# Conditioning products of a hybrid diffusion step: from two columns of the array to its four column groups

## The chip, the cores and the metric

The kernel runs on one core of one Trainium2 chip. The metric is the time of one execution in device microseconds (us). The core has TensorE (matmuls, PE in the profile, its weight loads PEld), VectorE (DVE), ScalarE (ACT), GpSimd (POOL) and SyncE (SP, which here only issues DMAs). Times in the traces count from the start of the span.

## The reference, cut to what matters

Two layers of one trunk are run for 128 context tokens and 512 latent tokens. Each layer shifts, scales and gates its two sub-layers with six vectors of 1024 numbers per conditioning vector. There are two conditioning vectors: the learned `c_ctx` for the context tokens and `c` for the latent ones.

```python
def ada_modulation(cond, w, b):
    m = jax.nn.silu(cond) @ w + b
    return jnp.split(m[:, None, :], 6, axis=-1)
...
    sh_a, sc_a, g_a, sh_f, sc_f, g_f = ada_modulation(c, p['w_ada'], p['b_ada'])
    h = rms_norm(x, p['norm_gain'][0]) * (1.0 + sc_a) + sh_a
...
    x = x + g_a * mix
    h = rms_norm(x, p['norm_gain'][1]) * (1.0 + sc_f) + sh_f
    return x + g_f * peer_ffn(h, p['peer_wq'], p['peer_subkeys'], p['peer_u'], p['peer_v'])
```

`w` is 1024 x 6144 in fp32 (24 MB per layer), and only two rows are multiplied with it. The rest of a layer is a token mixer (an mLSTM, a windowed attention, a differential attention) and a retrieval over 16384 small experts, which takes most of the time and isn't touched.

## The kernel before

Every engine runs its own program, written out by hand; semaphores order them. TensorE writes to eight PSUM banks: four `vbank`, emptied by DVE, and four `sbank`, emptied by ACT. `V.open` and `S.open` wait until the bank written four products ago is empty; `V.close` and `S.close` tell the reader. An fp32 matmul shows as two records of PE, each with its own weight load.

The conditioning product stands in two places of each layer.

*The head* (lines 531 to 547 on PE). The first 2048 of the 6144 columns come in four slices of 512 columns (2 MB each), through three buffers `wslot`: SP loads a slice into a buffer when the slice three before it has been read (`load`, line 1888 on). Per slice PE makes 8 matmuls (line 535), one for each 128 of the 1024 inputs: stationary is `conds`, 128 x 2 (silu of the two conditioning vectors, computed by ACT at line 1643), moving are 512 columns of the slice. The result is 2 x 512. DVE adds the bias, which lies on both partitions, and stores it in `ada` (2 x 2048; it shows as L961, the line of a helper). Then 16 PE transposes (line 546) turn the two rows of `ada` into columns, 128 numbers on 128 partitions, and the normalised input can be modulated. On SP the order of layer 0 is: slices 0 and 1, constants, x, then the vectors (`rows`, `bada`, `ngain`, `mstate`, counted by `vectors_in`; lines 1914 to 1917), slices 2 and 3, the copy of x to memory (1922), the input weights (1929). In layer 1 slices 0 to 2 come first, ahead of the vectors. DVE waits for `vectors_in`, PE doesn't.

*The late chunks* (`late_chunk`, lines 738 to 745). The other 4096 columns are computed inside the mLSTM stage, whose ten units PE, DVE and ACT work through in turn; the first eight units take two chunks of 256 columns each, one after the unit's transposes (L762) and one at the unit's end. A chunk's 1 MB goes to one of two buffers `WA`; SP issues it (L1947, its bias L1949) when the chunk two before it has been multiplied. Per chunk PE makes 8 matmuls (line 743, stationary 128 x 2, moving 128 x 256) and a ninth that adds the bias (line 744, one row of ones by one row of bias). ACT copies the 2 x 256 result to `late_row` (L1747). In a unit PE does, in this order: transposes (L762), even chunk, products with the turned weights (L752), products with the state (L727), state update (L774), key products of the unit after next (L727), odd chunk.

After the stage a barrier, then 16 transposes of late rows (line 789) and 8 matmuls (line 796) that copy a late row to all partitions: stationary is a constant 2 x 128 block that picks one of the two rows, moving is 2 x 512 of `late_row`; ACT copies these to `GB` (L1758). Then PE waits for DVE's mixer output and transposes it (L808).

Of the kernel before, what the change touches and what calls it, by code (L numbers as in the profile page):

```python
# [9 lines left out]
ALU = mybir.AluOpType  # L10
ACT = mybir.ActivationFunctionType
AX_X = mybir.AxisListType.X

P = 128
D = 1024
KD = D // P
# [25 lines left out]
ADA_CHUNK = 256  # L42


C_ID, C_TRIF, C_TRIB, C_ONE, C_MF, C_MB = 0, 128, 256, 384, 512, 640
# [3 lines left out]
C_SEL = 2176  # L49
# [27 lines left out]
A_P, A_WR, A_MIX = 14616, 27496, 39784  # L77
# [120 lines left out]
def hybrid_step(nc, io):  # L198
    with ExitStack() as ctx:
        def sb(name, shape, dt=F32):  # L200
            return ctx.enter_context(nc.sbuf_tensor(name, shape, dt))

        def sem(name):
            return ctx.enter_context(nc.semaphore(name))

        base = -(-nc.sbuf_base // 32) * 32
        AR = sb("AR", [P, ARENA])
# [11 lines left out]
        HT = AR[:, A_HT:A_HT + KD * N]  # L219
        ROWS = AR[:, A_ROWS:A_ROWS + N_ROWS]  # L220
        GB = sb("GB", [P, 2, 2, D])
        CON = sb("CON", [P, N_CONST])
        SM = sb("SM", [P, 1400])
        vbank = [ctx.enter_context(nc.psum_tensor(f"vbank{i}", [P, 512], F32)) for i in range(4)]
# [3 lines left out]
        small_at = [0]  # L228

        def small(n, dt=F32):  # L230
            a = small_at[0]
            small_at[0] += n
            assert small_at[0] <= 1400
            return SM[:, a:a + n]

        cond = small(16).rearrange("p (k c) -> p k c", c=2)
        conds = small(16).rearrange("p (k c) -> p k c", c=2)
        ngain = small(16).rearrange("p (w k) -> p w k", w=2)
# [26 lines left out]
        PR = AR[:, A_P:A_P + NT * IN_COLS].rearrange("p (t c) -> p t c", t=NT)  # L265
        ada = AR[0:2, A_P:A_P + 2 * D]
        bada = AR[0:2, A_P + 2 * D:A_P + 4 * D]
        MIX = AR[:, A_MIX:A_MIX + NT * D].rearrange("p (t c) -> p t c", t=NT)


        n = KD * IN_W
# [36 lines left out]
        WA = [HT[:, i * KD * ADA_CHUNK:(i + 1) * KD * ADA_CHUNK].rearrange("p (k n) -> p k n", k=KD) for i in range(2)]  # L308
        BA = [HT[0:1, 4096 + i * ADA_CHUNK:4096 + (i + 1) * ADA_CHUNK] for i in range(2)]

        def late_row(vec, a, n):

            at = (vec - 2) * D + a
            t, c = 1 + at // 1536, BQ + at % 1536
            return PR[0:2, t, c:c + n]
        cm = AR[:, A_X:A_X + NT * D].rearrange("p (d t h s) -> p d t h s", d=2, t=NT, h=4)
# [57 lines left out]
        cond_in = sem("cond_in")  # L374
        cond_ready = sem("cond_ready")
        ada_rows = sem("ada_rows")
        chunk_in = [sem(f"chunk_in{i}") for i in range(2)]
# [81 lines left out]
        def _(pe):  # L459
# [64 lines left out]

            pe.wait_ge(cond_ready, 1)

            for layer in range(DEPTH):
# [3 lines left out]
                for n in range(ADA_FIRST):  # L531
                    w = next_slice().rearrange("p (k n) -> p k n", k=KD)
                    ps = V.open(pe)
                    for k in range(KD):
                        ins = pe.matmul(ps[0:2, :], conds[:, k, :], w[:, k, :], start=(k == 0), stop=(k == KD - 1))
                    V.close(ins)
                    slice_done(V)
                ada_t.next(pe)
                if layer == 0:
                    pe.wait_ge(setup_in, 16 * 3)  # L540

                ps = V.open(pe)
                for v in range(2):
                    for k in range(KD):
                        a = v * D + k * P
                        ins = pe.transpose(ps[:, (v * KD + k) * 2:(v * KD + k) * 2 + 2], ada[:, a:a + P], ident[0:2, 0:2])
                V.close(ins)
# [190 lines left out]
                def late_chunk(i):  # L738

                    ac_t[i % 2].next(pe)  # L740
                    ps = S.open(pe)[0:2, 0:ADA_CHUNK]
                    for k in range(KD):
                        pe.matmul(ps, conds[:, k, :], WA[i % 2][:, k, :], start=(k == 0), stop=False)  # L743
                    S.close(pe.matmul(ps, ones[0:1, 0:2], BA[i % 2], start=False, stop=True))
                    chunk_read[-1].append(S.filled.n)
# [41 lines left out]
                for v in range(2):  # L787
                    for k in range(KD):
                        ins = pe.transpose(ps[:, (v * KD + k) * 2:(v * KD + k) * 2 + 2], late_row(3 + v, k * P, P),
                                           ident[0:2, 0:2])  # L790
                V.close(ins)
                for vec in (2, 5):
                    for c in range(2):
                        for half in range(2):
                            ps = S.open(pe)
                            S.close(pe.matmul(ps[:, :], CON[0:2, C_SEL + c * P:C_SEL + (c + 1) * P],
                                              late_row(vec, half * 512, 512), start=True, stop=True))
# [145 lines left out]
        def _(v):  # L943
# [16 lines left out]
            def tt(out, a, b, op):  # L960
                return v.tensor_tensor(out, a, b, op)  # L961
# [20 lines left out]

            v.wait_ge(setup_in, 16 * 3)

            for layer in range(DEPTH):
# [11 lines left out]
                for n in range(ADA_FIRST):  # L997
                    ps = V.take(v)
                    V.give(tt(ada[:, n * 512:(n + 1) * 512], ps[0:2, :], bada[:, n * 512:(n + 1) * 512], ALU.add))
                v.drain().then_inc(ada_rows, 1)  # L1000
# [594 lines left out]
        def _(a):  # L1595
# [46 lines left out]
            a.wait_ge(cond_in, 16)  # L1642
            a.activation(conds[:, :, :], cond[:, :, :], ACT.Silu).then_inc(cond_ready, 1)
            a.wait_ge(setup_in, 16 * 3)
            for layer in range(DEPTH):
# [95 lines left out]
                for u in range(len(au)):  # L1741
                    ps = S.take(a)
                    S.give(a.activation(pt[:, u % 2], ps[:, :].rearrange("p (h s) -> p h s", h=4), ACT.Copy))
                    for i in (2 * u, 2 * u + 1):
                        if i < 16:
                            ps = S.take(a)
                            S.give(a.activation(late_row(2 + i // 4, i % 4 * ADA_CHUNK, ADA_CHUNK), ps[0:2, 0:ADA_CHUNK],  # L1747
                                                ACT.Copy))
# [93 lines left out]
        def _(g):  # L1842

            uh = Tally(u_high)
            v_rows = io["v"].rearrange("l b p c -> (l b p) c")
            places = io["hidden"].rearrange("b p (t o) -> (b p t) o", o=1)
# [36 lines left out]
        def _(sp):  # L1883
# [15 lines left out]
            for layer in range(DEPTH):  # L1899
# [14 lines left out]
                sp.dma_start(ROWS[:, :], io["rows"][layer:layer + 1, :].broadcast_to([P, N_ROWS])).then_inc(vectors_in, 16)  # L1914
                sp.dma_start(bada, io["b_ada"][layer:layer + 1, 0:2 * D].broadcast_to([2, 2 * D])).then_inc(vectors_in, 16)
                sp.dma_start(ngain[:, :, :], io["ngain"][layer]).then_inc(vectors_in, 16)
# [183 lines left out]
```

## Time and profile before

| | us |
|---|---|
| median of 3 runs | 4971.42 (4969.86 to 4991.88) |
| the profiled execution, its time | 4987.61 |
| the profiled execution, its span | 4985.8 |
| PE busy in the span | 4813.5 (97%) |
| DVE busy | 2865.0 (57%) |
| ACT busy | 1622.3 (33%) |
| POOL busy | 1217.8 (24%) |
| mean granted TensorE clock, share of full | 0.971 |

In a timeline row stand the start, the length, engine, line, operation, output<-inputs, shapes and count of merged instructions, and in brackets the idle time of the engine before it and what ended it. A PE shape such as 128*2 128x256 is rows*columns of the stationary operand, then the moving one. In a row of a table by stretches stand for each engine the busy time and in brackets its instructions, then the granted clock as a share of 2.4 GHz (0.50 is 1.2 GHz), the busy share of the DMA engines and GB/s.

### The profile page before, as it was taken

What the parts mean: (1) busy time and instruction counts of PE and PEld (TensorE: products, weight loads), DVE (VectorE), ACT (ScalarE), POOL (GpSimd) and SP (SyncE); (2) the same over time, 40 slices, a digit from 0 to 9 for tenths busy, and PEclk for the clock granted to TensorE, in tenths of its full rate; (3) what the DMA queues carried; (4) which work ended last, traced back from release to release, by engine and by line L of the source; (5) the groups of instructions that cost most, each with busy time, mean ns of one, the idle gap of its engine ahead of it and who ended that gap; (6) DMA issues with size and microseconds to landing.
All of it is one profiled execution on the core that took longest, in us unless ns stands there. A gap on an engine that the chain in (4) does not pass through costs nothing.

```text
span 4985.8 us, 72118 instructions
## 1 busy us (share of the span) xinstructions
PE 4813.5 (97%) x27814; PEld 4189.6 (84%) x27814; DVE 2865.0 (57%) x7096; ACT 1622.3 (33%) x2558; POOL 1217.8 (24%) x772
## 2 busy tenths in 40 slices
PE   8899899999999999999988998999999999999998
PEld 5875499999999988888858744999999999888887
DVE  3763317874555247777647733188555552577776
ACT  2351222334444322222223502223344443322222
POOL 0000002332222357322100000033322223673221
PEclk9979899999999999999999898999999999999999
DMA  4104203333443478888631042033334443888885
GB/s 186 45 1 137 118 34 108 119 122 134 166 163 129 171 272 298 301 293 295 215 156 45 2 158 96 35 122 120 120 130 165 165 162 143 298 290 300 296 296 199
DMA packets 306630, 823.09 MB, mean 165 GB/s; under 512 B 32361, under 2 KB 133257, under 8 KB 298377
## 3 DMA queue, kind: packets, MB, share of 16 engines
q1 hardware_dynamic: 222220, 535.56, 30.9%
q0 software_dynamic: 45056, 134.38, 7.8%
q10 hardware_dynamic: 39168, 151.01, 7.8%
q8 instruction: 76, 1.25, 0.1%
q14 instruction: 110, 0.89, 0.1%
HBM read 655.68 MB, written 165.15 MB: 165 GB/s over the span
## 4 chain that ended last, share of the span: by engine, by line
PE 91%; DVE 4%; ACT 2%; DVEq 1%; DMA 1%; issue 1%; SPq 0%; POOL 0%; ACTq 0%
PE sbank L509 12%; PE sbank L510 12%; PE sbank L511 12%; PE sbank L915 5%; PE sbank L918 5%; PE sbank L921 5%; PE vbank L915 5%; PE vbank L921 5%; PE vbank L918 5%; PE sbank L896 5%; PE vbank L817 3%; DVE AR L961 3%; PE sbank L743 2%; PE sbank L836 1%; PE vbank L643 1%; PE sbank L840 1%
## 5 line engine op out<-in xcount | busy, mean ns | idle before, releaser
L1866 POOL TENSOR_TENSOR UL<-AR,UH 128x1024 fp32r<-128x1024 f32 x256 | 624.6, 2440 | 2950.1 <-ACT UH L1628 2950.1
L509 PE MATMUL sbank<-HTH,UH 128*128 128x320 f32 x4096 | 1273.6, 311 | 15.0 <-POOL UL L1866 15.0
L510 PE MATMUL sbank<-HTL,UH 128*128 128x320 f32 x4096 | 1267.7, 309 | 0.0
L511 PE MATMUL sbank<-HTH,UL 128*128 128x320 f32 x4096 | 1267.5, 309 | 0.0
L509 PEld LDWEIGHTS sbank<-HTH,UH 128*128 128x128 f32 x4096 | 771.0, 188 | 15.4 <-issue 15.4
L510 PEld LDWEIGHTS sbank<-HTL,UH 128*128 128x128 f32 x4096 | 771.0, 188 | 0.0
L511 PEld LDWEIGHTS sbank<-HTH,UL 128*128 128x128 f32 x4096 | 770.5, 188 | 0.0
L1531 DVE TENSOR_SCALAR AR<-CON,AR 128x128 f32<-128x128 f32 x1024 | 323.6, 316 | 569.2 <-PE sbank L896 568.9
L1638 ACT ACTIVATE AR<-sbank 128x320 f32<-128x320 f32 x512 | 224.5, 439 | 1162.9 <-PE sbank L511 1162.8
L1829 ACT ACTIVATE VH<-AR 128x1024 fp32r<-128x1024 f32 x256 | 271.5, 1061 | 961.7 <-PE vbank L921 960.9
L1860 POOL DMA_INDIRECT AR<-in_v,AR x256 | 342.5, 1338 | 667.1 <-DVE AR L1424 627.8
L961 DVE TENSOR_TENSOR AR<-AR 128x512 f32<-128x512 f32 (+6 forms) x486 | 359.8, 746 | 232.1 <-DMA AR<-hidden 188.8
L1532 DVE TENSOR_SCALAR AR<-CON,AR 128x128 f32<-128x128 f32 x1024 | 460.7, 450 | 0.0
L961 DVE TENSOR_TENSOR HWL<-AR,HWH 128x512 fp32r<-128x512 f32 x256 | 177.4, 693 | 345.6 <-ACT HWH L1836 344.4
L1424 DVE SCALAR_TENSOR_TENSOR AR<-AR 128x1024 f32<-128x1024 f32 x254 | 326.3, 1285 | 28.1 <-DMA AR<-in_v,AR 4.9
L961 DVE TENSOR_TENSOR VL<-AR,VH 128x1024 fp32r<-128x1024 f32 x256 | 312.1, 1219 | 32.3 <-ACT VH L1829 32.3
L915 PE MATMUL sbank<-VH,HWH 128*128 128x512 f32 x1024 | 317.3, 391 | 9.5 <-DVE HWL L961 9.5
L918 PE MATMUL sbank<-VL,HWH 128*128 128x512 f32 x1024 | 317.0, 391 | 0.0
L921 PE MATMUL sbank<-VH,HWL 128*128 128x512 f32 x1024 | 317.0, 391 | 0.0
L915 PE MATMUL vbank<-VH,HWH 128*128 128x512 f32 x1024 | 315.4, 389 | 0.0
L918 PE MATMUL vbank<-VL,HWH 128*128 128x512 f32 x1024 | 315.2, 389 | 0.0
L921 PE MATMUL vbank<-VH,HWL 128*128 128x512 f32 x1024 | 315.2, 389 | 0.0
(236 smaller groups left out, 7237.0 us busy)
## 6 DMA issues: line engine op xcount, KB each, us to landing
AR<-in_u SPq DMA_DIRECT2D x256, 512.0 KB, 3.2
AR<-in_v SPq DMA_DIRECT2D x256, 512.0 KB, 4.9
hidden<-AR ACTq DMA_DIRECT2D x256, 320.0 KB, 2.2
gates<-AR ACTq DMA_DIRECT2D x16, 4096.0 KB, 12.4
AR<-gates SPq DMA_DIRECT2D x64, 1024.0 KB, 8.5
AR<-hidden SPq DMA_DIRECT2D x256, 256.0 KB, 5.3
AR<-in_w_ada SPq DMA_DIRECT2D x32, 1024.0 KB
AR<-in_w_in SPq DMA_DIRECT2D x14, 1472.0 KB, 6.4
```

What stands on the lines that cost most here:

```text
L509: pe.matmul(ps, UH[:, b, k, :], HTH[:, k, cols], start=(k == 0), stop=False)
L510: pe.matmul(ps, UH[:, b, k, :], HTL[:, k, cols], start=False, stop=False)
L511: ins = pe.matmul(ps, UL[:, b, k, :], HTH[:, k, cols], start=False, stop=(k == KD - 1))
L915: pe.matmul(banks[2 * t + ch][:, :], HWH[:, b, rows], VH[:, b, ch * 512:(ch + 1) * 512], start=first, stop=False)
L918: pe.matmul(banks[2 * t + ch][:, :], HWH[:, b, rows], VL[:, b, ch * 512:(ch + 1) * 512], start=False, stop=False)
L921: ins = pe.matmul(banks[2 * t + ch][:, :], HWL[:, b, rows], VH[:, b, ch * 512:(ch + 1) * 512], start=False, stop=last)
L961: return v.tensor_tensor(out, a, b, op)
L1424: ins = v.scalar_tensor_tensor(ACC, VG[n % NV], hw0[:, n:n + 1], ACC, ALU.mult, ALU.add)
L1531: v.tensor_scalar(OH[:, k % 4, q, 1, :], iota, IGT[1][:, tok:tok + 1], None, ALU.is_equal)
L1532: ins = v.tensor_scalar(OH[:, k % 4, q, 0, :], iota, IGT[0][:, tok:tok + 1], IGT[2][:, tok:tok + 1], ALU.is_equal, ALU.mult)
L1860: g.indirect_dma_start(VG[n % NV], None, v_rows, bass.IndirectOffsetOnAxis(ap=eidx[:, n:n + 1], axis=0))\
L1866: g.tensor_tensor(UL[:, b % 2, :, :], UR[b % 2], UH[:, b % 2, :, :].bitcast(F32), ALU.subtract)\
```

## The change

The stationary operand becomes `CW`, 128 x 32 per 128 inputs: the two conditioning columns and 30 columns of zeros (POOL clears `CW` once at the start, ACT writes the silu into its first two columns). The 8 matmuls of a product go to four column groups of the array, two to each: matmul 4i+j goes to group j and writes partitions 32j to 32j+31 of the bank. So the sum over the 1024 inputs stands in four partial rows per conditioning vector, at partitions 0, 32, 64, 96 and 1, 33, 65, 97. The bias is added by a ninth matmul from partition 32 into partitions 0 to 31, in the head too, where DVE now only copies. Rows are stored as 128 partitions instead of 2. Whoever turned or spread the rows now multiplies with `sel32`, 128 x 32, which adds the four partial rows up: the transposes become matmuls with the row block (128 x 128) as stationary and two columns of `sel32` as moving operand, and the spreading matmuls take a column of `sel32`, repeated 128 times, as stationary one. DVE makes `sel32` once, from the identity. PE waits for the constants, `sel32` and `vectors_in` before its first conditioning product, and in layer 1 for the vectors of that layer.

```diff
+            def conditioned(ps, w, bias):
+
+                for i in range(2):
+                    for j in range(4):
+                        pe.matmul(ps[32 * j:32 * j + 32], CW[:, 4 * i + j, :], w[:, 4 * i + j, :], start=(i == 0),
+                                  stop=(i == 1 and j > 0), tile_position=(0, 32 * j))
+                return pe.matmul(ps[0:32], both, bias, start=False, stop=True, tile_position=(32, 0))
...
                 for n in range(ADA_FIRST):
                     w = next_slice().rearrange("p (k n) -> p k n", k=KD)
-                    ps = V.open(pe)
-                    for k in range(KD):
-                        ins = pe.matmul(ps[0:2, :], conds[:, k, :], w[:, k, :], start=(k == 0), stop=(k == KD - 1))
-                    V.close(ins)
+                    if n == 0:
+                        pe.wait_ge(vectors_in, 64 * (layer + 1))
+                        pe.wait_ge(setup_in, 16 * 3)
+                    V.close(conditioned(V.open(pe), w, bada[:, n * 512:(n + 1) * 512]))
                     slice_done(V)
...
-                        ins = pe.transpose(ps[:, (v * KD + k) * 2:(v * KD + k) * 2 + 2], ada[:, a:a + P], ident[0:2, 0:2])
+                        ins = pe.matmul(ps[:, (v * KD + k) * 2:(v * KD + k) * 2 + 2], ada[:, a:a + P], sel32[:, 0:2],
+                                        start=True, stop=True)
...
                     ac_t[i % 2].next(pe)
-                    ps = S.open(pe)[0:2, 0:ADA_CHUNK]
-                    for k in range(KD):
-                        pe.matmul(ps, conds[:, k, :], WA[i % 2][:, k, :], start=(k == 0), stop=False)
-                    S.close(pe.matmul(ps, ones[0:1, 0:2], BA[i % 2], start=False, stop=True))
+                    S.close(conditioned(S.open(pe)[:, 0:ADA_CHUNK], WA[i % 2], BA[i % 2]))
...
-                        ins = pe.transpose(ps[:, (v * KD + k) * 2:(v * KD + k) * 2 + 2], late_row(3 + v, k * P, P),
-                                           ident[0:2, 0:2])
+                        ins = pe.matmul(ps[:, (v * KD + k) * 2:(v * KD + k) * 2 + 2], late_row(3 + v, k * P, P),
+                                        sel32[:, 0:2], start=True, stop=True)
...
-                            S.close(pe.matmul(ps[:, :], CON[0:2, C_SEL + c * P:C_SEL + (c + 1) * P],
+                            S.close(pe.matmul(ps[:, :], sel32[:, c:c + 1].broadcast_to([P, P]),
                                               late_row(vec, half * 512, 512), start=True, stop=True))
...
             v.wait_ge(setup_in, 16 * 3)
+            v.tensor_reduce(sel32, ident.rearrange("p (j c) -> p c j", c=32), AX_X, ALU.add).then_inc(sel_ready, 1)
...
-                    V.give(tt(ada[:, n * 512:(n + 1) * 512], ps[0:2, :], bada[:, n * 512:(n + 1) * 512], ALU.add))
+                    V.give(v.tensor_copy(ada[:, n * 512:(n + 1) * 512], ps[:, :]))
```

## Rows read from the trace of the kernel before

**Rows 1.** The profile's page: busy time of engines; shares of the longest chain by engine.

```profile
PE 4813.5 (97%) x27814; PEld 4189.6 (84%) x27814; DVE 2865.0 (57%) x7096; ACT 1622.3 (33%) x2558; POOL 1217.8 (24%) x772
...
PE 91%; DVE 4%; ACT 2%; DVEq 1%; DMA 1%; issue 1%; SPq 0%; POOL 0%; ACTq 0%
```

**Rows 2.** Instructions by line: count, duration ns min/median/max, first and last start.

```profile
L743 PE MATMUL sbank<-AR,SM x512: 377/379/634, 392.8 to 2970.6; 128*2 128x256 f32 x171
```

**Rows 3.** Timeline of one mLSTM unit with its two chunks, PE.

```profile
404.32 0.66 PE L762 MATMUL sbank<-CON,AR 128*128 128x128 f32 x4
...
408.98 1.10 PE L752 MATMUL vbank<-AR 128*128 128x65 f32 x8
410.01 0.67 PE L727 MATMUL vbank<-AR 64*128 64x65 f32 x8
...
412.87 3.62 PE L743 MATMUL sbank<-AR,SM 128*2 128x256 f32 x16
...
416.94 0.66 PE L762 MATMUL sbank<-CON,AR 128*128 128x128 f32 x4
```

**Rows 4.** Timeline of the first chunk and of a later issue.

```profile
386.54 0.65 SPq L1947 DMA_DIRECT2D AR<-in_w_ada  x1
...
392.81 5.11 PE L743 MATMUL sbank<-AR,SM 128*2 128x256 f32 x16 [2.66 <-DMA AR<-in_b_ada]
...
409.08 0.55 SPq L1947 DMA_DIRECT2D AR<-in_w_ada  x1
```

**Rows 5.** Table by stretches, while that later chunk is in flight.

```profile
413.00:413.50 0.50, 0.50 (x3) 0.17 (x2) 0.44 (x2) 0.00 (x0) 0.00 (x0) 1.00 1.07 381
```

**Rows 6.** Timeline, PE: four records of 512 columns, in one and two row groups.

```profile
2528.76 1.88 PE L535 MATMUL vbank<-AR,SM 128*2 128x512 f32 x4
...
366.62 1.13 PE L666 MATMUL vbank<-AR 32*128 32x512 f32 x4
```

**Rows 7.** Timeline of the head of layer 0.

```profile
9.37 15.96 PE L535 MATMUL vbank<-AR,SM 128*2 128x512 f32 x32 [9.37 <-DMA AR<-in_w_ada]
...
12.49 6.34 SPq L1893 DMA_DIRECT2D AR<-in_w_ada  x2
...
29.85 1.28 DVE L961 TENSOR_TENSOR AR<-vbank,AR 2x512 f32<-2x512 f32 x2 [29.85 <-DMA SM<-in_state_m]
...
34.39 15.41 PE L535 MATMUL vbank<-AR,SM 128*2 128x512 f32 x32 [9.05 <-DMA AR<-in_w_ada]
...
50.61 1.15 PE L546 MATMUL vbank<-CON,AR 2*128 2x2 f32 x16 [0.82 <-DVEq L1000]
```

**Rows 8.** Timeline of the head of layer 1.

```profile
2492.49 1.29 SPq L1893 DMA_DIRECT2D AR<-in_w_ada  x3
...
2500.78 29.86 PE L535 MATMUL vbank<-AR,SM 128*2 128x512 f32 x64 [8.32 <-issue]
...
2517.18 1.28 DVE L961 TENSOR_TENSOR AR<-vbank,AR 2x512 f32<-2x512 f32 x2 [17.82 <-DMA SM<-in_state_m]
...
2531.45 1.14 PE L546 MATMUL vbank<-CON,AR 2*128 2x2 f32 x16 [0.82 <-DVEq L1000]
```

**Rows 9.** Timeline after the mLSTM stage: second spreading products, last copy, next transposes.

```profile
518.24 7.19 PE L796 MATMUL sbank<-AR,CON 2*128 2x512 f32 x8 [3.94 <-ACT GB L1758]
...
525.47 0.60 ACT L1758 ACTIVATE GB<-sbank 128x512 f32<-128x512 f32 x1 [1.11 <-PE sbank L796]
...
528.69 6.38 PE L808 MATMUL sbank<-CON,AR 128*128 128x128 f32 x40 [3.25 <-DVEq L1389]
```

**Rows 10.** Table by stretches of one granted clock: first chunk, other chunks, attention.

```profile
392.80:395.90 3.10, 3.09 (x8) 0.97 (x9) 0.00 (x0) 0.00 (x0) 0.00 (x0) 0.51 0.72 241
395.90:501.70 105.80, 101.32 (x582) 52.83 (x579) 36.88 (x129) 11.36 (x25) 0.00 (x0) 1.00 0.46 141
...
242.30:300.30 58.00, 56.75 (x224) 37.50 (x223) 33.73 (x157) 28.24 (x93) 0.00 (x0) 0.50 0.00 1
```

**Rows 11.** Timeline of the attention at the lower clock, PE.

```profile
279.06 2.08 PE L666 MATMUL vbank<-AR 32*128 32x512 f32 x4
```

More of the change, by code:

```diff
@@ L221, in hybrid_step @@
         GB = sb("GB", [P, 2, 2, D])
+        CW = sb("CW", [P, KD, 32])
         CON = sb("CON", [P, N_CONST])
-        SM = sb("SM", [P, 1400])
+        SM = sb("SM", [P, 1440])
         vbank = [ctx.enter_context(nc.psum_tensor(f"vbank{i}", [P, 512], F32)) for i in range(4)]
@@ L232, in small @@
             small_at[0] += n
-            assert small_at[0] <= 1400
+            assert small_at[0] <= 1440
             return SM[:, a:a + n]
         cond = small(16).rearrange("p (k c) -> p k c", c=2)
-        conds = small(16).rearrange("p (k c) -> p k c", c=2)
+        sel32 = small(32)
         ngain = small(16).rearrange("p (w k) -> p w k", w=2)
@@ L265, in hybrid_step @@
         PR = AR[:, A_P:A_P + NT * IN_COLS].rearrange("p (t c) -> p t c", t=NT)
-        ada = AR[0:2, A_P:A_P + 2 * D]
-        bada = AR[0:2, A_P + 2 * D:A_P + 4 * D]
+        ada = AR[:, A_P:A_P + 2 * D]
+        bada = AR[32:33, A_P + 2 * D:A_P + 4 * D]
+        both = CON[32:33, C_TRIB + 31:C_TRIB + 63]
         MIX = AR[:, A_MIX:A_MIX + NT * D].rearrange("p (t c) -> p t c", t=NT)
@@ L308, in hybrid_step @@
         WA = [HT[:, i * KD * ADA_CHUNK:(i + 1) * KD * ADA_CHUNK].rearrange("p (k n) -> p k n", k=KD) for i in range(2)]
-        BA = [HT[0:1, 4096 + i * ADA_CHUNK:4096 + (i + 1) * ADA_CHUNK] for i in range(2)]
+        BA = [HT[32:33, 4096 + i * ADA_CHUNK:4096 + (i + 1) * ADA_CHUNK] for i in range(2)]
         def late_row(vec, a, n):
@@ L314, in late_row @@
             t, c = 1 + at // 1536, BQ + at % 1536
-            return PR[0:2, t, c:c + n]
+            return PR[:, t, c:c + n]
         cm = AR[:, A_X:A_X + NT * D].rearrange("p (d t h s) -> p d t h s", d=2, t=NT, h=4)
@@ L375, in hybrid_step @@
         cond_ready = sem("cond_ready")
+        pad_ready = sem("pad_ready")
+        sel_ready = sem("sel_ready")
         ada_rows = sem("ada_rows")
@@ L525, in _ @@
             pe.wait_ge(cond_ready, 1)
+            pe.wait_ge(sel_ready, 1)
+            def conditioned(ps, w, bias):
[4 more added lines that the diff above has]
+                return pe.matmul(ps[0:32], both, bias, start=False, stop=True, tile_position=(32, 0))
             for layer in range(DEPTH):
@@ L532, in _ @@
                     w = next_slice().rearrange("p (k n) -> p k n", k=KD)
-                    ps = V.open(pe)
-                    for k in range(KD):
-                        ins = pe.matmul(ps[0:2, :], conds[:, k, :], w[:, k, :], start=(k == 0), stop=(k == KD - 1))
-                    V.close(ins)
+                    if n == 0:
+                        pe.wait_ge(vectors_in, 64 * (layer + 1))
+                        pe.wait_ge(setup_in, 16 * 3)
+                    V.close(conditioned(V.open(pe), w, bada[:, n * 512:(n + 1) * 512]))
                     slice_done(V)
                 ada_t.next(pe)
-                if layer == 0:
-                    pe.wait_ge(setup_in, 16 * 3)
                 ps = V.open(pe)
@@ L1642, in _ @@
             a.wait_ge(cond_in, 16)
-            a.activation(conds[:, :, :], cond[:, :, :], ACT.Silu).then_inc(cond_ready, 1)
+            a.wait_ge(pad_ready, 1)
+            a.activation(CW[:, :, 0:2], cond[:, :, :], ACT.Silu).then_inc(cond_ready, 1)
             a.wait_ge(setup_in, 16 * 3)
@@ L1746, in _ @@
                             ps = S.take(a)
-                            S.give(a.activation(late_row(2 + i // 4, i % 4 * ADA_CHUNK, ADA_CHUNK), ps[0:2, 0:ADA_CHUNK],
+                            S.give(a.activation(late_row(2 + i // 4, i % 4 * ADA_CHUNK, ADA_CHUNK), ps[:, 0:ADA_CHUNK],
                                                 ACT.Copy))
@@ L1844, in _ @@
             uh = Tally(u_high)
+            g.memset(CW[:, :, :], 0.0).then_inc(pad_ready, 1)
             v_rows = io["v"].rearrange("l b p c -> (l b p) c")
@@ L1914, in _ @@
                 sp.dma_start(ROWS[:, :], io["rows"][layer:layer + 1, :].broadcast_to([P, N_ROWS])).then_inc(vectors_in, 16)
-                sp.dma_start(bada, io["b_ada"][layer:layer + 1, 0:2 * D].broadcast_to([2, 2 * D])).then_inc(vectors_in, 16)
+                sp.dma_start(bada, io["b_ada"][layer:layer + 1, 0:2 * D]).then_inc(vectors_in, 16)
                 sp.dma_start(ngain[:, :, :], io["ngain"][layer]).then_inc(vectors_in, 16)
```

## Prediction

> **What bounds the kernel now.** I read the page first: PE is busy 97% of the span and the longest chain is PE for 91% [rows 1]. So work taken off PE shows in the time unless something else is late at that place. The retrieval, which takes most of PE's time, isn't touched; what is, stands in two places per layer, and each has to be read from its own stretch. By lines, the late chunks have 512 records of L743 [rows 2], 16 for each of 32 chunks. The timeline of a unit shows what one costs: 4.07 us from its first record to the next instruction of PE (412.87 to 416.94), and a unit with its two chunks takes 12.62 us (404.32 to 416.94) [rows 3], PE hardly idle. In the heads I looked at what PE waits for: in layer 0 it waits for slices (9.05 us before 34.39), in layer 1 it is busy throughout, and in both the vectors land late, at 29.85 and 2517.18, after PE has begun [rows 7, 8].
>
> **The product itself.** The 16 records of a chunk span 3.62 us, the last of them 0.38 long [rows 2, 3], so they stand (3.62 - 0.38)/15 = 0.216 us apart. 16 x 0.216 = 3.46, two records of the bias 0.43, and 4.07 - 3.89 = 0.18 is left for the two changes of the array's shape. The change puts the 16 records on four column groups. No row shows column groups. The bounds are 16 rounds as now, 4.07 us, and 4 rounds. The nearest rows are row groups of 32 and 64: eight records of 65 columns take 1.10 us on the whole array and 0.67 on two row groups [rows 3]; four of 512 columns take 1.88 and 1.13 [rows 6]. With 0.43 per round, 1.88 is 4 rounds + 0.16, and 1.13 is 2 rounds + 0.27: two groups run side by side entirely, for 0.11 us more. If four column groups do the same, a chunk takes 4 x 0.216 + 0.43 + 0.18 + 0.11 = 1.58 us. I take 1.7, near that end, since the rows show groups that share the time fully, with 0.1 for going from two groups to four. Weight loads of 32 columns instead of 2 run beside matmuls as those of L743 do now.
>
> A rule of the Trainium skill speaks against it (TensorE: Matmul & The Clock Gate, Part 3, "What overlaps and what doesn't"): weight loads run beside a matmul in flight only if the row group differs, and matmuls keep the program's order. Four column groups share all rows, and by that rule they would overlap little (that is the second case below). The trace disagrees for row groups: L727 issues all four records of one row group ahead of the other's, in strict order at most one of eight rounds would be saved (0.11 of 1.10 us), and the row has 0.67 [rows 3]. For column groups no run here shows it. The same page measures three column groups at 2.38 times; an estimate from that, 3.17 times for four, gives a chunk of 1.8 us and a sum of about -69.
>
> **The units.** PE's work per unit would be 12.62 - 2 x (4.07 - 1.7) = 7.88 us. What is late next is the load of the chunk. The first lands 6.27 us after its issue (386.54 to 392.81) [rows 4]. A buffer's round is: product 1.7, issue 0.1 us after its end (408.98 to 409.08) [rows 3, 4], landing 6.1 (a little under 6.27, whose issue shared the queue with the next): 7.9 us. Both limits meet. The two buffers' transfers now overlap for part of their time; together they need 2 MB in 7.9 us, 265 GB/s, and one alone already reaches 381 [rows 5], so I add nothing. DVE has 36.9 us of work in the 105.8 us of the chunks, about 4.4 per unit [rows 10], and ACT less; they stay hidden. So a unit takes 7.9 instead of 12.62: 4.7 x 8 units x 2 layers = 75.4 us gained. Bounds: 1.58 and a landing of 5.6 give 7.64 per unit, -80; 4.07 gives nothing.
>
> **The heads.** A product of 512 columns costs 4 x 0.43 + 0.86 (bias, on PE now) + 0.29 = 2.87, I take 3.0, against some 7 of now (29.86 for four, with a slow start) [rows 8]. But the bias makes PE wait for the vectors before its first product. Queued behind that wait is all of PE, and behind PE is SP: slice 3 shares a buffer with slice 0 and is issued when slice 0 has been read. In layer 0 PE starts at 29.85 instead of 9.37, at the lower clock at first (the rows start so now: 3.1 us at 0.51 before the first chunk [rows 10]), which costs some 1.7. Slice 0 ends at 34.55, slices 1 and 2 (landed by 34.39 [rows 7]) at 40.6. Slice 3 is issued at 34.6 instead of 18.8 (12.49 + 6.34) and lands 8.3 us later, as slice 0 of layer 1 does (2492.49 to 2500.78 [rows 8]): 42.9, its product ends at 45.9, against 49.80 (34.39 + 15.41). In layer 1 PE starts at 2517.2 instead of 2500.78; three slices end at 2527.9; slice 3 is issued at 2521.9, lands at 2530.2, ends at 2533.2 against 2530.64. So the heads win 3.9 and lose 2.6 us. SP's copy of x and the input weights queue behind slice 3; the weights waited for the last slice anyway, and the normalisation and its transposes cover what the copy takes from their load (a few us if not). The vectors' bias load shrinks from two rows to one, and DVE copies where it added, both at no cost.
>
> Then the selection: 16 matmuls with 128 x 128 stationary make 32 records; eight such records took 1.10 [rows 3], so 3.8 us instead of 1.15 [rows 7], on the path: +2.6 in each layer (at the lower clock 7.0, by 2.08 to 1.13 for the same four records [rows 6, 11]: +5.8, the upper bound; no less than +0). The heads together: -3.9 + 2.6 + 2 x 2.6 = +3.9 us.
>
> **After the stage.** The late selection runs at the lower clock, 7.0 us instead of about 2: 5 later. It is covered: PE waited 3.94 us for ACT before the second four spreading products [rows 9], so these slip by 1.3, and ACT's last copy, which ends at 526.07, may slip to 528.69, where PE waits for DVE [rows 9]. Cost 0; uncovered it would be 5 per layer. Spreading matmuls, copies by ACT from 128 partitions instead of 2, POOL's clearing and DVE's making of `sel32` once: same lengths or out of the way, 0.
>
> **The sum.** -75.4 + 3.9 = -71.5 us. The profiled execution, 4985.8 us of span and 4987.61 in all, would come to some 4916. It lies 16.2 above the median of the runs shown, 4971.42, inside their spread of 22; nothing in the sum depends on that, so the sum goes to the median: 4900 us.
>
> **The rivals.**
> *Half the overlap.* An fp32 matmul is two records on the same group, and if records keep their order, a group can start only beside the second record of the one before: 9 rounds instead of 16. A chunk takes 9 x 0.216 + 0.43 + 0.29 = 2.66 and a unit 9.8, -45 in all; a slice takes 5.0, the heads end at 51.5 and 2539 instead of 49.8 and 2530.64, with the selections +15. 4941 us. For it: it is how a queue in order would do it. Against it: the two row groups of rows 3.
> *No overlap.* The change then doesn't do what it says. Chunks gain nothing (+3 us in all for the shape changes), and the late start in the heads bites: four slices of 8.0 us end at 63.5 and 2551, with the selections +39. 5013 us. For it: no row shows column groups, and four of them read every partition at four places at once. Against it: the row groups.
> *The clock stays low in the units.* This ends on the slower side by one mechanism. Now long runs of L743 stand at the start, and after 3.1 us of them the clock is full for the 105.8 us of the stage [rows 10]. With the change these runs are a third as long, and short matmuls fill most of a unit. Attention, made of such, ran 58 us at half clock with PE busy for 56.75 of them [rows 10]. At half clock the rest of a unit (4.48) takes about 8.1 (by 2.08 to 1.13) and its chunks 6.3: 14.4 instead of 12.62, +1.8 where the forecast has -4.7. It decides from 69% of the stage on: 16 x (1.8 x 0.69 - 4.7 x 0.31) + 3.9 = 0. All of the stage: 5003 us. Against it: the first product still streams for some 3 us at that clock, as the one that raised it.
>
> **How the numbers follow.** Forecast, full overlap at full clock: 0.60, 4900, by its bounds and the scatter of runs 4878 to 4925. Half: 0.16, 4941. Low clock for part of the stage: 0.06, between 4925 and 4985; for nearly all of it: 0.07, 5003. No overlap: 0.08, 5013. Left over: 0.03. The range 4878 to 4965 takes in the forecast, half the overlap with its own spread, and a short low clock. About 0.5% (25 us) is what a measurement of this kernel can tell from no change. Faster: 0.60 + 0.13 of half + 0.03 = 0.76. Same: 0.11, the rest of half and of part-low, and some of the left. Slower: 0.07 + 0.08 less what falls inside 0.5% = 0.13.
>
> **What would show it.** In the timeline of a unit, the 16 records of a chunk should span about 1.0 us instead of 3.62, with records of four groups starting within 0.1 us of each other; the unit should repeat every 7.9 us, with PE's waits before chunks on the load, below 1 us. Chunk spans of 2 us mean half the overlap, 3.5 none. PE's first product should start at 29.9 and 2517.2, and the last one of the heads end near 45.9 and 2533. The table by clock should show full clock soon after the first chunk. I'm wrong if loads of two chunks in flight slow each other well past 6.3 us, or if the units' gain comes back as waits for DVE after the stage.

## The result and the profile after

The changed kernel takes 4944.36 us (median; 4939.74 to 4960.57) against 4973.32 (4969.66 to 4992.65) of the kernel before, run beside it: a ratio of 0.9939, 95% interval 0.9925 to 0.9953. That is 29 us less where 71.5 were forecast. The profiled execution has a span of 4950.6 us (before 4985.8) and a mean granted clock of 0.962 (before 0.971).

Lines of the changed kernel: product L536, its bias L538, selection in the head L557, late selection L798, spreading L805; a unit's transposes L771, products with the turned weights L761, with the state and the key products L739, state update L783; chunk load L1959; mixer transposes L817.

The page after: PE's busy time and the longest chain, as in [rows 1].

```profile
PE 4743.7 (96%) x27894; PEld 4190.6 (85%) x27894; DVE 2865.1 (58%) x7097; ACT 1620.7 (33%) x2558; POOL 1221.1 (25%) x773
...
PE 90%; DVE 4%; DMA 2%; ACT 2%; DVEq 1%; issue 1%; SPq 0%; POOL 0%; ACTq 0%
```

PE's busy time fell by 69.8 us, about what the sum promised for the time. The span fell by 35.2: half of what PE no longer does came back as idle time. Where the forecast was missed, the landmarks of the two traces tell. The input product is PE's first product on the modulated input (L564 before, L576 after), the last output product the last matmul of the retrieval, and the eight units run from the transposes of the first unit to those of the ninth:

| stretch | before | after | change | forecast |
|---|---|---|---|---|
| start to input product, layer 0 | 62.35 | 65.46 | +3.1 | -1.3 |
| last output product of layer 0 to input product, layer 1 | 51.1 | 63.0 | +11.9 | +5.2 |
| eight units, layer 0 (first transposes to ninth) | 104.6 | 81.9 | -22.7 | -37.7 |
| eight units, layer 1 | 104.5 | 83.1 | -21.4 | -37.7 |
| sum | | | -29.1 | -71.5 |

The two ends of the units in layer 0, before and after:

```profile
389.03 1.12 PE L762 MATMUL sbank<-CON,AR 128*128 128x128 f32 x4 [1.20 <-DVEq L1315]
...
493.59 0.66 PE L762 MATMUL sbank<-CON,AR 128*128 128x128 f32 x4
```

```profile
398.49 1.11 PE L771 MATMUL sbank<-CON,AR 128*128 128x128 f32 x4 [1.20 <-DVEq L1325]
...
480.40 0.66 PE L771 MATMUL sbank<-CON,AR 128*128 128x128 f32 x4
```

The stretch from the input product to the first unit (attention above all), which isn't touched, is 6.3 us longer in layer 0 and 10.5 shorter in layer 1. That and 2.0 us elsewhere make the two profiled executions 35 apart and not 29. Over the eleven traces of this case this stretch takes 311 to 335 us, so the landmarks of one execution are trusted here only for the stretch that they bound.

Timeline of PE in the units of layer 0, as in [rows 3]: one unit at full clock from 423.46 on, a fall of the clock at 428.9, and a wait for a load at 452.36.

```profile
422.87 0.66 PE L771 MATMUL sbank<-CON,AR 128*128 128x128 f32 x4
423.46 1.07 PE L536 MATMUL sbank<-AR,CW 128*32 128x256 f32 x16
424.46 0.61 PE L538 MATMUL sbank<-AR,CON 1*32 1x256 f32 x2
425.00 1.11 PE L761 MATMUL vbank<-AR 128*128 128x65 f32 x8
...
428.76 1.13 PE L739 MATMUL vbank<-AR 64*128 64x128 f32 x4 [0.76 <-DVE AR L970]
429.82 1.93 PE L536 MATMUL sbank<-AR,CW 128*32 128x256 f32 x16
...
441.61 0.66 PE L771 MATMUL sbank<-CON,AR 128*128 128x128 f32 x4
...
449.55 0.66 PE L771 MATMUL sbank<-CON,AR 128*128 128x128 f32 x4
452.36 1.58 PE L536 MATMUL sbank<-AR,CW 128*32 128x256 f32 x16 [2.15 <-DMA AR<-in_b_ada]
453.87 1.05 PE L538 MATMUL sbank<-AR,CON 1*32 1x256 f32 x2
454.86 1.97 PE L761 MATMUL vbank<-AR 128*128 128x65 f32 x8
```

The 16 records of a chunk span 1.07 us where they spanned 3.62, and the next work starts 1.54 us after the first record (423.46 to 425.00) where it started after 4.07. At half clock the same records span 1.93. A unit at full clock, with only 0.30 us of waiting for a load, is 441.61 to 449.55: 7.94 us. Then a load is late (named by the bias, which is issued right behind its chunk), PE stands 2.15 us, and what follows runs at half clock.

SP's issues of chunks around that wait, as the last row of [rows 4]:

```profile
441.70 0.55 SPq L1959 DMA_DIRECT2D AR<-in_w_ada  x1
...
444.21 0.55 SPq L1959 DMA_DIRECT2D AR<-in_w_ada  x1
```

The load issued at 444.21 has landed when PE starts at 452.36: 8.15 us. It was issued 2.5 us behind the other one. The trace's semaphore updates give the landings of all loads. Before, those of the units landed after 5.9 to 6.4 us throughout, issued 4.6 us or more apart; only the second of each layer's opening pair, issued 1.2 us behind the first, took 7.9. After, five loads were issued 2.1 to 2.5 us behind another one and landed after 8.1 to 8.5 us. In two of these pairs, both in layer 1, the first load was late too, after 7.3 and 7.7 us, and it was the one that PE waited for:

```profile
2866.35 0.55 SPq L1959 DMA_DIRECT2D AR<-in_w_ada  x1
...
2868.48 0.55 SPq L1959 DMA_DIRECT2D AR<-in_w_ada  x1
...
2873.69 1.94 PE L536 MATMUL sbank<-AR,CW 128*32 128x256 f32 x16 [1.35 <-DMA AR<-in_b_ada]
```

Stretches of one granted clock in the units, layer 0, as in [rows 10], and the stretch in which the head of layer 1 begins:

```profile
398.20:422.10 23.90, 20.80 (x126) 11.74 (x126) 7.95 (x27) 2.34 (x5) 0.00 (x0) 0.50 0.69 216
422.10:428.90 6.80, 6.04 (x57) 3.79 (x50) 2.36 (x10) 1.36 (x3) 0.00 (x0) 1.00 0.61 186
428.90:435.70 6.80, 6.80 (x43) 2.90 (x44) 2.19 (x8) 0.98 (x2) 0.00 (x0) 0.50 0.56 168
435.70:452.80 17.10, 14.11 (x128) 8.94 (x131) 7.96 (x28) 2.73 (x6) 0.00 (x0) 1.00 0.80 252
452.80:466.40 13.60, 13.60 (x82) 7.25 (x74) 4.03 (x14) 1.36 (x3) 0.00 (x0) 0.50 0.51 158
...
2480.30:2511.00 30.70, 8.85 (x34) 1.45 (x34) 5.26 (x8) 6.88 (x12) 0.00 (x0) 0.50 0.72 291
```

Before, the clock was low for 6.8 us at the start of the units and then full to their end; after, 44.0 of 81.9 us are at half clock in layer 0 and 37.5 of 83.1 in layer 1.

Timeline of the head of layer 0, as in [rows 7]:

```profile
29.56 3.57 PE L536 MATMUL vbank<-AR,CW 128*32 128x512 f32 x16 [29.56 <-DMA SM<-in_state_m]
...
34.03 1.92 PE L536 MATMUL vbank<-AR,CW 128*32 128x512 f32 x16
...
34.13 0.33 SPq L1905 DMA_DIRECT2D AR<-in_w_ada  x1
...
43.80 3.27 PE L536 MATMUL vbank<-AR,CW 128*32 128x512 f32 x16 [4.05 <-DMA AR<-in_w_ada]
...
48.88 5.99 PE L557 MATMUL vbank<-SM,AR 128*128 128x2 f32 x32 [0.83 <-DVEq L1010]
```

And of layer 1, as in [rows 8]:

```profile
2477.98 1.28 SPq L1905 DMA_DIRECT2D AR<-in_w_ada  x3
...
2502.15 3.64 PE L536 MATMUL vbank<-AR,CW 128*32 128x512 f32 x16 [24.20 <-issue]
...
2507.66 0.33 SPq L1905 DMA_DIRECT2D AR<-in_w_ada  x1
...
2517.24 3.12 PE L536 MATMUL vbank<-AR,CW 128*32 128x512 f32 x16 [2.27 <-DMA AR<-in_w_ada]
2520.29 1.91 PE L538 MATMUL vbank<-AR,CON 1*32 1x512 f32 x2
...
2523.02 6.99 PE L557 MATMUL vbank<-SM,AR 128*128 128x2 f32 x32 [0.83 <-DVEq L1010]
```

A slice takes 1.92 us plus bias at full clock and 3.6 plus bias at half. In layer 1 PE stands idle for 24.2 us, the clock falls at 2480.3, and the first slice and most of the second run at half of it, the last one too, and the selection: 6.99 us, against 5.99 in layer 0 (part at full) and 1.15 for the transposes of before.

After the stage, as in [rows 9]:

```profile
492.38 6.99 PE L798 MATMUL vbank<-SM,AR 128*128 128x2 f32 x32 [3.98 <-DVEq L966]
499.23 9.68 PE L805 MATMUL sbank<-AR,SM 128*128 128x512 f32 x16
...
515.66 7.19 PE L817 MATMUL sbank<-CON,AR 128*128 128x128 f32 x40 [6.75 <-DVEq L1399]
```

The late selection takes 6.99 us. The mixer transposes wait for DVE as before and start 23.3 us after the start of the late selection (492.4 to 515.7), as they did (505.4 to 528.7): it cost nothing.

### The profile page after: what moved, and what is told of

Its sections match the earlier page's. It is cut to its first block, busy times and chain, and to the rows that moved or that the text cites. A ratio compares the mean times of both kernels' runs of the same rounds, so it can differ in the third digit from the quotient of the medians.

```text
span 4950.6 us, 72283 instructions
## 1 busy us (share of the span) xinstructions
PE 4743.7 (96%) x27894; PEld 4190.6 (85%) x27894; DVE 2865.1 (58%) x7097; ACT 1620.7 (33%) x2558; POOL 1221.1 (25%) x773
## 4 chain that ended last, share of the span: by engine, by line
PE 90%; DVE 4%; DMA 2%; ACT 2%; DVEq 1%; issue 1%; SPq 0%; POOL 0%; ACTq 0%
PE sbank L514 12%; PE sbank L513 12%; PE sbank L515 12%; PE sbank L924 5%; PE sbank L927 5%; PE sbank L930 5%; PE vbank L930 5%; PE vbank L927 5%; PE vbank L924 5%; PE sbank L905 5%; PE vbank L826 3%; DVE AR L970 2%; PE sbank L845 1%; PE vbank L655 1%; DMA AR<-in_b_ada 1%; PE sbank L849 1%
```

## Experiments

Two theories of the missing 43 us stood at the beginning. The first, L: loads of two chunks in flight slow each other, PE waits about 2 us, and each wait lets the clock fall. The rival, C: the stage now consists of short matmuls, and the clock falls whether PE waits for a load or not. A third question was what the heads cost by themselves. The first four kernels ran on one chip (before: 4976.89 us), the next three on a second (4971.51), the last two on a third (4981.63).

| kernel | median, us | ratio to before | 95% interval | input product, layer 0; head, layer 1 | eight units, layer 0; 1 |
|---|---|---|---|---|---|
| units only | 4936.10 | 0.9925 | 0.9909 to 0.9942 | 62.2; 51.1 | 88.2; 88.9 |
| heads only | 4991.57 | 1.0022 | 0.9997 to 1.0047 | 66.8; 63.2 | 104.5; 108.9 |
| whole chunks | 4906.85 | 0.9861 | 0.9844 to 0.9877 | 65.8; 61.3 | 67.8; 69.6 |
| no loads | 4912.87 | 0.9887 | 0.9862 to 0.9913 | 67.4; 61.9 | 66.3; 73.4 |
| old product, late load | 5042.57 | 1.0138 | 1.0116 to 1.0160 | 64.4; 50.9 | 136.5; 135.2 |
| units, whole chunks | 4919.14 | 0.9889 | 0.9868 to 0.9911 | 64.1; 51.0 | 73.3; 67.3 |
| before, whole chunks | 4985.87 | 1.0021 | 1.0001 to 1.0040 | 62.9; 51.0 | 107.3; 106.9 |
| whole chunks, again | 4912.29 | 0.9869 | 0.9854 to 0.9885 | 66.4; 62.0 | 73.8; 69.2 |
| units, whole chunks, again | 4914.24 | 0.9862 | 0.9844 to 0.9880 | 64.3; 51.0 | 85.8; 80.4 |

The landmarks are those of each kernel's profiled execution.

**Units only and heads only.** In the first the heads are those of before, the late chunks those of the change; the second is the other way round.

```diff
-                    if n == 0:
-                        pe.wait_ge(vectors_in, 64 * (layer + 1))
-                        pe.wait_ge(setup_in, 16 * 3)
-                    V.close(conditioned(V.open(pe), w, bada[:, n * 512:(n + 1) * 512]))
+                    ps = V.open(pe)
+                    for k in range(KD):
+                        ins = pe.matmul(ps[0:2, :], CW[:, k, 0:2], w[:, k, :], start=(k == 0), stop=(k == KD - 1))
+                    V.close(ins)
```

> Late chunks of the change, heads of the kernel before (two columns, bias added by DVE, no wait of PE for the vectors). In the profiles of before and after the start of the input product moved by +3.1 us in layer 0 and by +11.7 in layer 1 (against the end of layer 0), the mLSTM stage by -22.5 and -21.2. If the heads' loss is the change's own (late start, late fourth slice, selection at half clock), it goes away: 4944 - 15 = 4929 us, input product of layer 0 back at 62.3. If what stands in the heads was the scatter of the clock, the time stays at 4944.

```diff
-                    S.close(conditioned(S.open(pe)[:, 0:ADA_CHUNK], WA[i % 2], BA[i % 2]))
+                    ps = S.open(pe)[0:2, 0:ADA_CHUNK]
+                    for k in range(KD):
+                        pe.matmul(ps, CW[:, k, 0:2], WA[i % 2][:, k, :], start=(k == 0), stop=False)
+                    S.close(pe.matmul(ps, ones[0:1, 0:2], BA[i % 2], start=False, stop=True))
```

> Heads of the change, late chunks, late selection and spreading as before. By the steps read from the profiles the heads cost 3.1 + 11.7 us and nothing else moves: 4973 + 15 = 4988 us, mLSTM stage at 104.6 us with full clock. If the heads' loss was scatter: 4973. If the parts don't add up (a gain of the units that is lost because of the heads), e1 and this one together differ from -29 us.

Units only: 40.8 us below the kernel before. Heads only: 14.7 above it. Together -26.1, against the change's -29: the parts add up within the intervals. The time of heads only doesn't show a loss by itself, since its interval takes in no change at all (-1.5 to +23 us). The landmarks do: in all five traces with the heads of the change the two head stretches are 13.6 to 16.5 us longer than before. Some of that may come back right behind the head of layer 1: the untouched stretch there takes 311.2 to 313.4 us in these five traces and 314.8 to 334.6 in the six with the heads of before. No run shows why. The units only were expected at 4929 and came out at 4936. Their heads are those of before, to 0.2 us, but their units take 88.2 and 88.9 us, 6 more in each layer than in the change, with half clock for 55.7 and 56.2 us.

**Whole chunks.** The change, with every late chunk laid out in memory as it is loaded: one run of 8 KB per partition instead of eight of 1 KB.

```diff
-                    sp.dma_start(WA[i % 2], io["w_ada"][layer, n].rearrange("p (k n) -> p k n", k=KD)[:, :, c0:c0 + ADA_CHUNK])\
+                    sp.dma_start(WA[i % 2].rearrange("p k n -> p (k n)"), io["w_late"][layer, i])\
```

> Kernel after, with the late chunks stored in memory as they are loaded: 8 KB in one run per partition instead of eight runs of 1 KB; nothing else changed. Theory L (loads): two loads in flight make the second land 8.2 us after its issue instead of 6.1, PE waits 2 to 3 us for it, the clock falls after the wait and the next unit takes 13.4 us instead of 7.9. Then shorter loads (the heads' slices move at 410 to 450 GB/s, so some 4.5 us) end the waits, the clock stays full after the first unit, a unit takes 7.5, the stage about 66 us instead of 82, the time about 4912. Theory C (products): the clock falls because the spread products are too short to hold it, waits or not. Then it keeps falling, the stage stays at 75 or more, the time at 4930 or more.

70 us below the kernel before. Behind each layer's opening pair, a load issued 2.1 us behind another now lands after 5.9 to 7.0 us and the others after 4.8 to 5.3, where the change has 8.1 to 8.5 and mostly 6.0 to 6.4. PE, two units, and the table of the stretch at full clock:

```profile
419.39 0.66 PE L771 MATMUL sbank<-CON,AR 128*128 128x128 f32 x4
...
426.97 0.66 PE L771 MATMUL sbank<-CON,AR 128*128 128x128 f32 x4
428.22 1.07 PE L536 MATMUL sbank<-AR,CW 128*32 128x256 f32 x16 [0.59 <-DMA AR<-in_b_ada]
...
402.70:457.30 54.60, 50.41 (x464) 31.59 (x460) 27.04 (x95) 9.56 (x21) 0.00 (x0) 1.00 0.70 254
```

A unit takes 7.58 us (419.39 to 426.97), the waits for loads from the second unit on are 0.59 us or less in this layer, and the clock stays full for 54.6 us. That is what L expects: with the long waits gone, a stage of short matmuls held the clock, and C alone doesn't explain the change.

**No loads.** The change, with only the first two chunks of a layer loaded and the rest multiplied from the same buffers.

```diff
-                for i in range(16):
-                    if i >= 2:
-                        sp.wait_ge(sca_filled, chunk_read[layer][i - 2])
+                for i in range(2):
```

> Kernel after, but only the first two late chunks of each layer are loaded; the other fourteen products read the same two buffers again without waiting (so the late rows are wrong). No load is left that PE could wait for. L: full clock after the first unit, 7.5 us per unit, stage 62 to 66 us, 4908 us. C: the clock falls as now, half the units at 13 to 14 us, stage 75 or more, time 4930 or more.

Layer 0 runs as L says: 66.3 us, units of 7.57, no fall among them. Layer 1 doesn't: with no load to wait for, the clock fell twice.

```profile
2864.54 0.71 PE L739 MATMUL vbank<-AR 64*128 64x128 f32 x4 [0.62 <-DVE AR L971]
2865.18 1.94 PE L536 MATMUL sbank<-AR,CW 128*32 128x256 f32 x16
...
2827.60:2865.20 37.60, 35.40 (x328) 22.34 (x326) 18.69 (x67) 6.83 (x15) 0.00 (x0) 1.00 0.02 5
2865.20:2878.80 13.60, 13.60 (x85) 7.42 (x84) 5.66 (x19) 1.36 (x3) 0.00 (x0) 0.50 0.01 1
```

After a wait for DVE of 0.62 us (the kernel before has such waits too, of up to 0.77 us), PE had no idle time at all for 13.6 us, and these 13.6 us ran at half clock. So L isn't the whole of it.

**Old product, late load.** The kernel before, where the load of the odd chunk is issued only when the even one has been read, so that PE waits for it in every unit.

```diff
-                        sp.wait_ge(sca_filled, chunk_read[layer][i - 2])
+                        sp.wait_ge(sca_filled, chunk_read[layer][i - 1 if i % 2 else i - 2])
```

> Kernel before (two columns, 4.07 us per chunk), but SP issues the load of each odd chunk only when the even chunk of the same unit has been read. It lands some 6.1 us later, PE is ready for it after 3.9, so PE waits 2.2 us in every unit, as long as the waits after which the clock fell in the kernel after, but beside the old, long products. Theory L (the wait lets the clock fall, whatever the product): falls in most units; a unit at half clock would take over 20 us; stage well above 122. Theory C (short products): the long products hold the clock, a unit takes 12.6 + 2.2 = 14.8, stage 122 us instead of 104.6, 4973 + 35 = 5008.

136.5 and 135.2 us for the eight units, 71 us above the kernel before in all.

```profile
403.03 6.33 PE L743 MATMUL sbank<-AR,SM 128*2 128x256 f32 x16 [2.23 <-DMA AR<-in_b_ada]
...
410.40 3.62 PE L743 MATMUL sbank<-AR,SM 128*2 128x256 f32 x16
...
395.00:401.70 6.70, 5.53 (x37) 3.49 (x35) 2.97 (x12) 0.37 (x1) 0.00 (x0) 1.00 0.47 138
401.70:408.50 6.80, 5.47 (x13) 1.61 (x14) 1.00 (x3) 0.00 (x0) 0.00 (x0) 0.50 0.53 175
408.50:418.80 10.30, 9.54 (x56) 5.10 (x54) 2.71 (x10) 1.34 (x3) 0.00 (x0) 1.00 0.23 71
```

A wait of 2.23 us brings the clock down with the old product as well: its records then span 6.33 us instead of 3.62. A unit of 12.6 pays the wait, about 2.2, and some 2.5 for the clock. But the low clock is short here: of the 14 stretches at half clock that begin behind the first chunks, ten lasted 6.8 us and four 3.4. All 14 ended while a chunk's product was running: the long product is what PE does when the clock comes back. In the kernels with the spread product the stretches go on for up to 54.6 us. That is the part of C which holds.

**Units, whole chunks; before, whole chunks.** The 8 KB runs with the heads of before, and in the kernel before itself (the same edit of the load).

> Heads of the kernel before, late chunks of the change, each stored in one run of 8 KB per partition (e1 and e2 together). If the parts add up: 4907 - (8 to 15) = 4892 to 4899 us, stage 66 to 70 us in both layers, heads as before. If the chunks' gain needs the change's heads, it stays at 4907.

> Kernel before with the late chunks stored in one run of 8 KB per partition, product and heads as before. The stage was bound by PE at full clock (units of 12.61 us, no wait for a load but the first), so a shorter load gains only in the wait for the first chunk, 2 us per layer: 4969 us, within 0.5% of before. If the layout by itself were the gain of the second kernel: 4935 or less.

The kernel before gains nothing from the 8 KB runs (ratio 1.0021): its loads had time enough. So the 41 us that they bring to the change come from waits that only the change has, and from the clock behind them. The other kernel missed what was expected of it by 20 us and more: 4919. It ran on another chip than whole chunks had, so both were run again, side by side.

> The change with each late chunk in one run of 8 KB per partition, a second time, so that it shares its chip with the next kernel. Theory (the load's wait is what lets the clock fall): some 65 us below the kernel before, as the first time (-70), with the mLSTM stage near 69 us in each layer and landings of a chunk below 6.5 us. Rival (the first time was luck of the clock): nearer to the change itself, some 30 below the kernel before.

> The heads of the kernel before, with the spread late chunks in runs of 8 KB, a second time, beside the same with the heads of the change. If the heads of the change cost the 15 us that they cost alone, this is 10 to 18 us below the kernel beside it, some 80 below the kernel before. If the clock at the start of the stage depends on what ran ahead of it (in the profile of the first time layer 0 began at half clock), the two come out within 6 us of each other.

Whole chunks repeat: -69 us. With the heads of before it is -67, no better, although its heads are shorter by 2.1 and 11.0 us in the profiles. In these two profiles the stage took it back: 12.0 and 11.1 us more than in the kernel beside it. But the same kernel's first profile has stages of 73.3 and 67.3 us, where these are 85.8 and 80.4, so the stage scatters by as much from one execution to the next. The clock, layer 0 of the last kernel:

```profile
419.30:432.90 13.60, 13.14 (x124) 8.19 (x116) 5.40 (x20) 2.73 (x6) 0.00 (x0) 1.00 0.70 260
432.90:487.60 54.70, 51.97 (x254) 35.46 (x254) 27.13 (x86) 8.14 (x12) 0.00 (x0) 0.50 0.42 154
```

PE was busy for 13.14 of the 13.6 us before this fall, and its timeline has no wait of over 0.23 us from 426 to 440; still it fell, and stayed low past the last unit.

**What the waits of all traces say together.** For every wait of PE of over 0.45 us that begins at full clock from the second unit to the ninth: does the clock fall within 4.5 us of its beginning?

| | spread product (7 kernels) | old product (before, heads only, before with whole chunks) | old product, late load |
|---|---|---|---|
| wait for a load, 1.35 to 2.7 us | 8 of 8 | none | 10 of 10 |
| wait for a load, 0.45 to 1.14 us | 0 of 7 | none | none |
| wait for DVE before key products, 0.62 to 0.77 us | 11 of 29 | 3 of 13 | left out (loads wait beside it) |
| falls with no wait of over 0.27 us in the 4.5 us ahead of them | 3 | 0 | 0 |
| longest stretch at half clock that begins there | 54.6 us | 6.8 us | 6.8 us |

Long waits always cost the clock, under either product. A wait of 0.6 to 0.8 us costs it at times, under either product. Without any such wait it fell three times (twice in units only, once in the last kernel), always under the spread product. And what the product plainly decides is how soon it comes back: the kernel before with whole chunks and the kernel of the units with whole chunks have the same heads and the same loads, and the stretches at half clock that begin there last 3.4 and 6.8 us in the one and 6.8 to 54.6 in the other. Which of the short waits are followed by a fall, and whether the heads of before go with a worse clock in the stage behind them (as in units only and in the last kernel, but not in the first profile of the same kernel), no run here settles.

## Why the prediction was right in direction and wrong in size

- **The product: right.** Forecast 1.58 to 1.7 us per chunk, measured 1.54. Four column groups run side by side entirely: 16 records of 256 columns take the time of four and a little (1.07 us), 16 of 512 take 1.92. Half the overlap and no overlap are out. The Trainium skill's page "TensorE: Matmul & The Clock Gate", Part 3, "What overlaps and what doesn't", has matmuls start and end strictly in the program's order and weight loads run beside a matmul only if its row group differs. In its table four column groups aren't measured, three give 2.38 times. The trace disagrees with the overlap that this would allow: all 16 records share their rows, each has its own weight load, and they take 1.07 us against 3.62, 3.4 times less; the records of the four groups start within 0.02 us of each other.
- **A unit: right where the clock is full.** 7.94 us in the change (forecast 7.9), 0.30 of it a wait for a load; without a limit from loads 7.57.
- **The step that failed: "one alone already reaches 381, so I add nothing".** Two loads in flight do cost each other time: 8.1 to 8.5 us instead of 6.1 for one issued 2.1 to 2.5 us behind another, and at times 7.3 or 7.7 for the first of the two. A buffer's round becomes 1.54 + 0.1 + 8.2 = 9.8 us instead of 7.9, and PE waits 1.35 to 2.15 us at four of its chunks. The row with the 381 GB/s also has the DMA engines' busy share: 1.07 with one load in flight [rows 5], which leaves a second one nothing but a share of theirs. And the trace of before had a price for it, the 7.9 us of the opening pair. The prediction named just this as what would make it wrong. By itself it is small: these waits and one of 0.30 add up to 2.5 us in layer 0 and 5.2 in layer 1.
- **What it set off: the clock, a rival with too small a chance (0.13 in both its forms, 0.06 for what came, "between 4925 and 4985").** The cost is worked out so: a unit at half clock takes 12.0 us (8.13 from 454.86 to the next transposes at 462.99, and 1.04 + 1.87 + 0.99 for transposes, product and bias), at full clock 7.57, so a microsecond at half clock loses 1 - 7.57/12.0 = 0.37. Layer 0 has 44.0 - 6.8 = 37.2 us more of it than before, 13.7 lost; layer 1 has 30.7 more, 11.3 lost. With the waits that is 16.2 and 16.5, against 15.0 and 16.3 missing from the forecast of 37.7 each. Of these 67.9 us more at half clock, 41.0 stand behind waits for loads, 6.8 behind a wait for DVE, and 20.1 in the opening stretch of the stage, around the waits for DVE and for the first chunk that the kernel before has too (2.81 us for the chunk, before 2.66). So the loads, with their waits and the clock behind them, account for some 23 of the 31 us that the units are short of. The step that made the chance small was "the first product still streams for some 3 us at that clock, as the one that raised it". At half clock the spread product streams 1.93 us and stands between short matmuls, and the clock stayed low for 6.8 to 23.9 us in the change where the old product had it back within 6.8. The rival had its mechanism right, and the opening stretches came as it says. For the later falls it had the trigger wrong: it needed no wait, and four of the five falls of the change behind the first chunks follow a wait for a load.
- **The Trainium skill has a case of this trigger.** In these traces the clock fell at 18 of 18 waits for a load of 1.35 us and more. The Trainium skill's page "TensorE: Matmul & The Clock Gate", "HAM oscillation — how this bites in real kernels", tells of a kernel that loses the clock at every wait for a load; its matmuls between two waits take less time than the wait. The traces agree on the trigger, but here PE works 14 us or more between two such waits and loses the clock all the same.
- **The heads: the term +3.9 was mis-sized, +15.0 by the landmarks.** In layer 0 the steps came near the forecast up to the last slice: start 29.56 (29.85), slice 3 issued 34.13 (34.6), landed 43.80 (42.9). Then the clock, down in the wait for it, made the product and its bias last 4.2 us instead of 3.0, and the selection took 5.99 instead of 3.8: the selection starts 1.7 us earlier than the transposes did, not 3.9, and lasts 4.8 longer. In layer 1 slice 3 was issued 5.5 us after PE's start instead of 4.7, landed 9.6 us later instead of 8.3 and took 5.0 instead of 3.0, all but the landing for the clock; so the selection starts 6.1 us later instead of 2.6, and takes 5.9 longer. The prediction had 7.0 us as the bound of a selection at half clock and took the other end, though PE stands idle for 24 us ahead of this head by its own argument. The landing I can only argue for: the copy of x is issued 0.4 us behind the slice, as it was in layer 1 before, where slice 3 landed after 12.0 us.
- **After the stage: right.** 6.99 us of selection (7.0), and covered.
- **The whole.** The change with 8 KB runs came out at -70 and -69 us, where -71.5 was forecast, but that is in part luck. In its two profiles the units are 71.7 and 66.1 us shorter than before (forecast 75.4) and the heads 13.6 and 15.0 longer (forecast 3.9), together -58.1 and -51.1; the rest of the gain doesn't show in the stretches that the edits touch. No version measured was clearly faster.

## What to carry to other kernels

When a change shortens the work that hides a load, put the load's landing with its neighbour in flight into the sum, not the landing alone, and look at the length of its runs: here 8 KB runs instead of 1 KB cost nothing, did nothing for the old kernel, and were worth 40 us to the new one. Work taken off a TensorE that was the bound is worth its length only as long as the clock stays up; a long streaming product in a stage is also what brings the clock back, and where it goes, each wait of 1.35 us or more for a load must be priced with the stretch at half clock that follows. Price work behind a long idle time of TensorE at half clock from the start.

## What was not expected of the hardware

- Four column groups of fp32 matmuls overlap entirely: 1.07 us against 3.62 for 256 columns, at half clock 1.93.
- Two 1 MB loads in flight, in runs of 1 KB: the later, issued 2.1 to 2.5 us behind, lands after 8.1 to 8.5 us instead of 6.1. In runs of 8 KB: 5.9 to 7.0 instead of 4.9.
- The granted clock fell after a wait of PE of 0.62 us, and three times with none of over 0.27 us, among them after 13.6 us of which PE had been busy for 13.14; and it stayed at half for 13.6 us in which PE was busy without a gap.
